# ScalarE's order inside an attention step: exponentials, transposed copy, groups beside

### What is the reference?

```python
# first block, sliding window with sinks
s = einsum('bnqhgd,bnkhd->bnhgqk', qb, kk) * (A_HD ** -0.5)
s = where(mask, s, -inf)
m = maximum(s.max(axis=-1), sink)
e = exp(s - m[..., None])
p = e / (e.sum(axis=-1) + exp(sink - m))[..., None]
o = einsum('bnhgqk,bnkhd->bnqhgd', p, vv)
y = (o * silu(z)) @ w_out          # z: gate, projected from the layer's input

# second block, each of its branches
s = where(mask, einsum(q, k) * scale, NEG)
o = einsum(where(mask, softmax(s), 0), v)
```

### What was edited?

In each step ScalarE's exponentials of unit `at` are issued ahead of the copy of the transposed unit `at - 2` and of the fillers' work (weight casts, tanh of gates); before, they were issued behind both. Nothing else differs, and the other engines' programs are the same.

```diff
                 for at, fillers in enumerate(lay.steps):
                     if 0 <= at - 4:
                         split_unit(lay, at - 4)
+                    if at <= last:
+                        exponentials(at)
                     if 0 <= at - 2 <= last:
                         turned_copy(at - 2)
                     for g in fillers:
                         turn(g, lay.within.get(g.key, ()) if g else ())
-                    if at <= last:
-                        exponentials(at)
                 split_unit(lay, last)
```

### What did one profiled run look like?

One profiled execution on the slowest core, in us unless ns is written; L12 is line 12 of the kernel. 1 busy time (PEld: TensorE's weight loads), 2 busy tenths in 40 slices (PEclk: granted clock), 3 DMA queues, 4 the chain that ended last, 5 costly groups with the idle time before them and its releaser, 6 DMA issues.

```text
span 1746.3 us, 30221 instructions
## 1 busy us (share of the span) xinstructions
PE 1627.2 (93%) x12262; PEld 1496.5 (86%) x12262; DVE 1178.3 (67%) x2130; ACT 885.4 (51%) x1780; POOL 257.5 (15%) x254
## 2 busy tenths in 40 slices
PE   3998989999999789889998999999989999999987
PEld 3975989988899789669878989999988989989986
DVE  3774585367766877446666678775866678775864
ACT  3574464355555733345655334666455334565543
POOL 1112121022211021001121111112011111112011
PEclk9996989999999899869999999999999999999998
DMA  6420466534445332206317564443547554443541
GB/s 162 124 74 24 110 136 134 124 95 104 115 142 168 101 93 73 73 25 149 118 49 147 152 145 145 122 121 97 186 134 149 151 137 135 133 127 98 175 146 49
DMA packets 258084, 207.12 MB, mean 119 GB/s; under 512 B 76846, under 2 KB 250625, under 8 KB 257818
## 3 DMA queue, kind: packets, MB, share of 16 engines
q1 hardware_dynamic: 248998, 200.80, 41.6%
q10 hardware_dynamic: 8948, 4.40, 1.6%
HBM read 204.13 MB, written 1.05 MB: 117 GB/s over the span
## 4 chain that ended last, share of the span: by engine, by line
PE 65%; DVE 20%; ACT 7%; issue 3%; DMA 3%; POOL 1%; ACTq 0%; POOLq 0%; DVEq 0%
PE psum L885 62%; DVE weights_lo L1699 8%; PE psum L1018 3%; DMA weights<-in_b_w_in 2%; ACT weights_hi L1291 2%; ACT normed_hi L1384 1%; DVE normed_lo L1867 1%; DVE residual L1847 1%; DVE arena L1880 1%; ACT squares L1382 1%; DVE arena L1885 1%; DVE neg_max L2036 1%; POOL squares L2499 1%; DVE arena L1714 1%; DVE arena L1785 0%
## 5 line engine op out<-in xcount | busy, mean ns | idle before, releaser
L885 PE MATMUL psum<-normed_hi,weights_hi 128*128 128x256 f32 (+1 forms) x1872 | 562.1, 300 | 36.2 <-DVE weights_lo L1699 18.5
L885 PE MATMUL psum<-normed_lo,weights_hi 128*128 128x256 f32 (+1 forms) x1872 | 540.6, 289 | 0.0
L885 PE MATMUL psum<-normed_hi,weights_lo 128*128 128x256 f32 (+1 forms) x1872 | 539.8, 288 | 0.0
L1699 DVE TENSOR_TENSOR weights_lo<-weights,weights_hi 128x1024 fp32r<-128x1024 f32 (+1 forms) x374 | 461.0, 1274 | 79.8 <-ACT weights_hi L1291 79.6
L1291 ACT CAST weights_hi<-weights 128x1024 fp32r<-128x1024 f32 (+1 forms) x374 | 372.9, 1037 | 122.2 <-PE psum L885 74.0
L885 PEld LDWEIGHTS psum<-normed_hi,weights_hi 128*128 128x128 f32 x1872 | 361.0, 193 | 52.2 <-issue 39.8
L885 PEld LDWEIGHTS psum<-normed_lo,weights_hi 128*128 128x128 f32 x1872 | 361.5, 193 | 1.7
L885 PEld LDWEIGHTS psum<-normed_hi,weights_lo 128*128 128x128 f32 x1872 | 361.5, 193 | 0.0
L885 PE MATMUL psum<-arena 128*64 128x128 f32 (+17 forms) x2160 | 312.7, 316 | 13.9 <-issue 6.8
L885 PE MATMUL psum<-arena_rounded,weights_hi 128*128 128x256 f32 (+1 forms) x1536 | 294.2, 293 | 19.4 <-DVE arena_rounded L2015 10.1
L885 PEld LDWEIGHTS psum<-arena 64*128 64x128 f32 (+8 forms) x2160 | 224.7, 180 | 86.3 <-issue 58.3
(11 more groups left out here) (252 smaller groups left out, 1811.0 us busy)
## 6 DMA issues: line engine op xcount, KB each, us to landing
weights<-in_w_in SPq DMA_DIRECT2D x56, 1024.0 KB, 5.3
weights<-in_b_w_in SPq DMA_DIRECT2D x32, 1024.0 KB, 9.1
weights<-in_c_w_in SPq DMA_DIRECT2D x16, 1024.0 KB, 5.5
weights<-in_a_w_in SPq DMA_DIRECT2D x12, 1024.0 KB, 5.3
weights<-in_w_up SPq DMA_DIRECT2D x12, 1024.0 KB, 5.1
weights<-in_w_in SPq DMA_DIRECT2D x34, 256.0 KB, 4.6
weights<-in_a_w_in SPq DMA_DIRECT2D x32, 256.0 KB, 4.6
weights<-in_a_w_out SPq DMA_DIRECT2D x8, 1024.0 KB, 5.2
```

Source lines behind the costliest of these rows:

```text
L885: return do.matmul(out, lhsT, rhs, start=start, stop=stop, skip_group_check=True)
L1699: do.tensor_tensor(lo(p)[:, c, :], raw(p)[:, c, :], hi(p)[:, c, :].bitcast(F32), ALU.subtract) \
```

### What were the times without the change?

| | |
|---|---|
| time, median of 3 runs | 1750.79 us (1750.77 to 1751.56) |
| the profiled execution | 1748.08 us, span 1746.3 us |
| TensorE matmul busy | 1627.2 us, 93% of the span |
| VectorE busy | 1178.3 us, 67% |
| ScalarE busy | 885.4 us, 51% |
| GpSimd busy | 257.5 us, 15% |
| granted TensorE clock, mean | 0.956 |
| chain that ended last | PE 65%, DVE 20%, ACT 7% |

### What did the forecast say?

The prediction took TensorE as the bound in the second block, busy throughout, and waiting in first-block attention. It added 1.2 + 1.5 + 0.75 = 3.4 us, giving 1754.2 us, range 1747.5 to 1762.

### Did it help?

Change in run time: +1.9%.

With the change the kernel takes 1783.71 us (median; 1777.48 to 1789.30), against 1750.78 us before in the same comparison: ratio 1.0188, 95% interval 1.0149 to 1.0226, so 33 us slower (26 to 40). The profiled execution took 1786.77 us, its span is 1784.9 us, and the mean granted clock is 0.944 against 0.956. Each engine executes the same instructions; only ScalarE's order differs.

The account below looks back on a forecast made before the run.

Parts of the forecast that it names:

- In the second-block layers the change can hardly act: Both second-block layers: TensorE busy 50.00 of 50 us, fillers' matmuls hide the transposed copy; nothing expected there.
- Starting them first does not start them much earlier; what stood ahead moves back: First-block attention layers: exponentials mostly wait for VectorE's maximum, so the work formerly ahead is delayed; no size of its own.
- The first block, 3.4 us forecast: Both first-block attention layers: delays reaching TensorE of 1.2 + 1.5 + 0.75 us, 3.4 us slower in sum.
- 1.2 us from the earlier steps: First-block step with a group beside it: a third of VectorE's 3.7 us slip reaches TensorE, 1.2 us, an estimate.
- 1.5 us from two waits: First layer's tail without groups: TensorE's next transposition waits for the late copy, 0.75 us later, counted twice.
- The 0.75 us for the second attention layer: Second attention layer's tail without groups: the late copy delays TensorE's next transposition by 0.75 us, counted once.
- One step inside it: First-block step with a group: tanh ends after 130.2, VectorE's multiply slips 3.7 us, a third reaches TensorE.
- The forecast's other side: First block: earlier exponentials close TensorE's gaps, returning half of 11 us clock cost, 1745 us; faster by over 0.2%: 0.18.

### Why was the prediction wrong?

The forecast was 1754.2 us, 3.4 us slower, with a range to 1762; measured were 1783.7 us. The direction was right; the step that failed is the one that set the larger part of the kernel to zero.

- **The main cause.** ScalarE works its instructions in order. Placed at the head of a step, the exponentials of a unit wait there for VectorE's maximum of that same unit, in the first of the second-block attentions 57.9 us in all, against 4.5 us before, and ready work stands behind them. Two things suffer: the copy of a transposed unit, for which TensorE waits before it transposes the next, and the weight casts, for which VectorE waits before it subtracts the low parts (30.8 us against 2.4), whereupon its next maximum is late and ScalarE waits again. TensorE, idle for 0.2 us in that stretch before, stood for 7.8 us, 4.6 of them for the copy, and its matmuls took 3.4 us longer. Each second-block attention stretch went from 151.5 to 162.5 us, 22.0 us of the 33 together. With the new order in these two layers alone the kernel was 1.40% slower (1.15 to 1.64), with the new order in the two first-block attentions alone 0.32% (0.10 to 0.55).
- **"In the second-block layers the change can hardly act": wrong.** It rested on TensorE being busy for 50.00 of 50 us and on the fillers hiding the copy. A fully busy TensorE shows that another order on ScalarE has nothing to win there; it does not show how much delay it can bear. The slack was not read, and VectorE's dependence on the casts behind the exponentials was seen only in one first-block step. With only the casts and tanh behind the exponentials, the copy ahead of them again, the stretch took 157.0 us and the kernel 0.93% more (0.59 to 1.27): half of the 11.0 us is the casts' part, and the copy adds the other half. With the casts ahead again and the copy last in the step it took 158.0 us and the kernel 0.80% more (0.51 to 1.09); that order delays the copy behind the casts and tanh as well, so it shows that a late copy costs time, but not its exact share of the change. Neither is the cause alone.
- **"Starting them first does not start them much earlier; what stood ahead moves back": right**, and it is the mechanism of the loss. It was applied to the first block only, not to the layers that lost most.
- **The first block, 3.4 us forecast: right within its interval, in part by luck.** With the new order there alone it cost 5.6 us (1.8 to 9.6). In the first attention layer TensorE's waits inside the steps rose from 9.2 to 12.0 us with the change, 2.8 more, where 2.7 were forecast. But the forecast had 1.2 us from the earlier steps, those with fillers, and 1.5 us from two waits in the steps without them at the layer's end; the trace has 2.3 and 0.6. For the layer's end the forecast had the copy, now behind the exponentials, come 0.75 us after the GpSimd scaling for which TensorE used to wait. That mechanism came: TensorE's two waits for the scaling, 2.89 and 2.41 us, became waits for the copy, 2.78 and 3.10 us with the change, and 3.58 and 3.10 us (0.69 us longer each) with the new order in the first block alone. The 0.75 us for the second attention layer did not come: TensorE's waits there were 4.5 us before, 4.6 us with the change and 3.9 us with the new order in the first block alone. TensorE's two longest waits in the first layer, by what they waited for, with the change:

```profile
PE psum L1018 <- ACT arena L1455: 10.0, 4, 3.6
PE psum L1018 <- POOL arena L2499: 1.2, 1, 1.2
```

- **One step inside it was wrong.** In a step with fillers, VectorE's multiply with a gate was to slip by 3.7 us, behind a tanh that now comes after the exponentials, and a third of that was to reach TensorE (the 1.2 us). In the step where it was forecast the multiply followed 0.48 us after the start of the exponentials, before (126.49 and 126.01) and after (130.80 and 130.32): it did not need the tanh of that step. What VectorE did wait for was the cast, 1.47 us before its low parts; and TensorE's 2.3 us in these steps came mostly from one wait of 3.58 us for the copy, for which the forecast had no term there. The step, with the change:

```profile
130.32 0.51 ACT L1468 ACTIVATE arena<-arena,neg_max 128x256 f32<-128x256 f32 x1 [8.46 <-DVE exp_sink L2044]
...
130.80 1.30 DVE L1751 SCALAR_TENSOR_TENSOR arena<-arena,gate_tmp 128x272 f32<-128x272 f32 x1
133.56 2.36 DVE L1699 TENSOR_TENSOR weights_lo<-weights,weights_hi 128x1024 fp32r<-128x1024 f32 x2 [1.47 <-ACT weights_hi L1291]
```

- **The forecast's other side, a granted clock that recovers in the first layer, did not come**: between the same two matmuls of that layer it was 0.83 over 73.4 us before and 0.73 over 84.3 us after. That fall is not all the change's: with the same order in that layer, and the old one in the second block, it was 0.82 over 78.6 us. The forecast had no term for a lower clock. With the change the loss of one second-block stretch splits into 7.6 us more idle time and 3.4 us longer matmuls at 0.98; with only the casts and tanh moved the clock stayed at 1.00 and the stretch still lost 5.5 us, so waiting comes first and the clock adds to it.
- **Left open**: 1.40% + 0.32% fall 0.16% short of 1.88%; the intervals cover it, and no run looks for more. Likewise 22.0 us in the two second-block stretches and 5.6 us in the first block leave some 5 of the 33 us (26 to 40) without a place. How much of the first layer's loss is clock was not measured apart.

### What carries over to other kernels?

On an in-order engine an instruction belongs where its input is about to be ready, not where its result is wanted: before moving one forward, read what it would wait for at the new place and what ready work it would then hold up. A stretch in which one engine is busy all the time has nothing to win from another order on a second engine, but may have much to lose; read its slack from when each hand-over is done and when it is used. If two engines feed each other inside a step (here casts to low parts, maxima to exponentials), a wait at the head of one comes back through the other.

### What did the runs show of the hardware?

In the attention steps TensorE's granted clock was lower in some stretches with waits of a few microseconds, but the waits alone do not determine it. In the second-block attentions it was 0.98 in both layers with the change, where TensorE's longest wait was 2.6 us, 0.99 with the copy last in the step, where it was 2.8 us, 1.00 with only the casts and tanh moved, where it was 1.8 us, and 1.00 before, where it was 0.2 us. In the first attention layer the same waits went with different clocks. With the change TensorE stood 3.58 us until 108.62, and the three stretches of 10 us from 100 to 130 us had 0.86, 0.79 and 0.83; with the new order in the first block alone it stood 3.58 us there too, and they had 0.93, 0.90 and 1.00. With the old order in that layer TensorE waited 1.4 and 1.6 us there: the kernel before kept 1.00 in all three, and the kernel with the new order in the second block alone had 1.00, 0.89 and 0.94. What sets the difference was not measured.

The clock's level moves with the time from run to run: with the change, four executions between 1777.48 and 1789.30 us had mean clocks between 0.949 and 0.941, the fastest the highest. In the second-block attentions, by contrast, stretches repeat to 0.1 us between the two layers of one execution in all kernels but one (151.5 twice, 157.0 twice, 162.5 twice; with the new order in the second block alone 163.6 and 162.3), which made them the better measure here.
